# Moving the products of p with w_ple behind the last expert, and applying the gate's 1/rms in the sigmoid

## The edit

The loads of p and w_ple go behind the loads of the first expert's chunks; p, w_ple and the transposed p now lie in YC, and the products in ring chunks 6 and 7. The transposes of p and the eight products stand behind TensorE's loop over the extra items; the transposes of tile 12 stand ahead of the eighth product. Tiles 12 to 15 are transposed unscaled, straight from h, and the sigmoid multiplies its input by 1/rms. The diff:

```diff
--- before.py
+++ after.py
@@ -150,14 +150,14 @@
         scur = scr[:, 2092:2095].bitcast(u32)
         at_most_half = scr[0:1, 2110:2110 + E]
         ahead = scr[:, 2100:2102]
-        pnat = VV[:, 0, 2:4, :].rearrange("p a n -> p (a n)").rearrange("p (j d) -> p j d", j=NT)
-        pT = QK[:, 0, :, :]
+        pnat = YC[:, 0, :].rearrange("p (j d) -> p j d", j=NT)
+        wple_sb = YC[:, 1:3, :]
+        pT = YC[:, 3, :].rearrange("p (k t) -> p k t", k=2)
         gbuf, ubuf, sbuf = XT[:, 0:2, :], XT[:, 2:4, :], XT[:, 4:6, :]
         aT = XT[:, 6:8, :].rearrange("p a (b s) -> p (a b) s", b=4)
         ys = QK[:, 1, :, :]
         xTm = VV[:, 0, 0:2, :].rearrange("p a (b s) -> p (a b) s", b=4)
-        wple_sb = VV[:, 1, :, :].rearrange("p a n -> p (a n)").rearrange("p (k n) -> p k n", k=2)
-        PW = YC
+        PW = ring[:, 6:8, :].rearrange("p a (b n) -> p (a b) n", b=2)
 
         wpg_sb = ring[:, 0:4, :].rearrange("p a (b n) -> p (a b) n", b=2)
         gfin = ring[:, 5, 0:D]
@@ -185,7 +185,7 @@
         dup_ps = bank(4)[:, 0:4].rearrange("p (a t) -> p a t", a=2)
 
         def ple_bank(u):
-            return bank(u % 2 + (6 if u < 5 else 0))
+            return bank(6 + u % 2)
 
 
         V_MIX, V_A, V_B, V_MOE, V_PLE, V_BS = 0, 8, 12, 16, 24, 32
@@ -305,16 +305,15 @@
             sp.wait_ge(S["unit_done"], N_PROJ)
             for c in (8, 9):
                 sp.dma_start(chunk_dst(c), chunk_src(0, c)).then_inc(arrived[c], 16)
-            sp.wait_ge(S["unit_done"], N_SGU)
-            sp.dma_start(pnat, p_v).then_inc(S["p_in"], 16)
-            sp.wait_ge(S["pv_done"], 32)
-            sp.dma_start(wple_sb, wple_v).then_inc(S["wple_in"], 16)
             sp.wait_ge(S["unit_done"], 32)
             for c in (0, 1, 6, 7):
                 sp.dma_start(chunk_dst(c), chunk_src(0, c)).then_inc(arrived[c], 16)
             sp.wait_ge(S["bias_part"], 3)
             for c in (10, 11):
                 sp.dma_start(chunk_dst(c), chunk_src(0, c)).then_inc(arrived[c], 16)
+
+            sp.dma_start(pnat, p_v).then_inc(S["p_in"], 16)
+            sp.dma_start(wple_sb, wple_v).then_inc(S["wple_in"], 16)
 
             def load_item(i, e):
                 for c in range(NCHUNK):
@@ -565,22 +564,12 @@
                 if j >= 1:
                     act.wait_ge(S["xs_ready"], 2 * NT + j)
                     act.dma_start(rows_v[:, j - 1, :], XS[:, (j - 1) % 2, :]).then_inc(xs_stored[j - 1], 16)
-            def ple_evac(u):
-                act.wait_ge(S["pw_done"], u + 1)
-                act.activation(PW[:, u // 2, (u % 2) * 512:(u % 2) * 512 + 512], ple_bank(u), ACT.Copy)\
-                   .then_inc(S["pw_evac"], 1)
-
-            ple_evac(0)
-            ple_evac(1)
             act.wait_ge(S["xs_ready"], 3 * NT)
             act.dma_start(rows_v[:, NT - 1, :], XS[:, (NT - 1) % 2, :]).then_inc(xs_stored[-1], 16)
             act.dma_start(sums_v, h[:, :, :]).then_inc(S["h_stored"], 16)
-            for u in range(2, 5):
-                ple_evac(u)
             act.wait_ge(S["route_step"], step("shift"))
             act.activation(gate4[:, :, :], gate4[:, :, :], ACT.Exp).then_inc(S["gexp_ready"], 1)
-            for u in range(5, 8):
-                ple_evac(u)
+
             def item(i):
                 for c in range(2):
                     act.wait_ge(S["g_ready"], i * 2 + (c + 1))
@@ -612,15 +601,25 @@
                     act.wait_ge(S["ple_ready"], 2 * j + 2)
                 square(h[:, j, :], s, j, junk)
 
+            def ple_evac(u):
+                act.wait_ge(S["pw_done"], u + 1)
+                act.activation(PW[:, u // 2, (u % 2) * 512:(u % 2) * 512 + 512], ple_bank(u), ACT.Copy)\
+                   .then_inc(S["pw_evac"], 1)
+
             def gate_sigmoids(j):
+                act.wait_ge(S["rstd_ready"], POW.index((5, j)) + 1)
                 for c in range(2):
                     k = 2 * j + c
                     act.wait_ge(S["unit_done"], 32 + k + 1)
                     if k >= 2:
                         act.wait_ge(S["ple_ready"], k - 1)
-                    act.activation(sg[:, c, :], bank(4 + c), ACT.Sigmoid).then_inc(S["sg_ready"], 1)
-
-            for j in range(NT):
+                    act.activation(sg[:, c, :], bank(4 + c), ACT.Sigmoid, scale=rstd[:, 5, j:j + 1]).then_inc(S["sg_ready"], 1)
+
+            for u in range(7):
+                ple_evac(u)
+            tail_square(5, 0)
+            ple_evac(7)
+            for j in range(1, NT):
                 tail_square(5, j)
             for j in range(NT):
                 gate_sigmoids(j)
@@ -633,11 +632,15 @@
                 return pe.matmul(dst, lhsT, rhs, start=start, stop=stop, skip_group_check=shared)
 
             def transpose_tile(n):
-                pe.wait_ge(S["xs_ready"], n + 1)
+                if n < 12:
+                    pe.wait_ge(S["xs_ready"], n + 1)
+                else:
+                    pe.wait_ge(sum_in[n - 12], 16)
                 if n >= 2:
                     pe.wait_ge(S["tp_evac"], n - 1)
                 for k in range(KD):
-                    last = pe.transpose(PAIR[n % 2][:, k, :], XS[:, n % 2, k * P:(k + 1) * P], ident[:, :])
+                    rows = XS[:, n % 2, k * P:(k + 1) * P] if n < 12 else h[:, n - 12, k * P:(k + 1) * P]
+                    last = pe.transpose(PAIR[n % 2][:, k, :], rows, ident[:, :])
                 last.then_inc(S["tp_done"], 1)
 
             pe.wait_ge(S["consts"], 5)
@@ -795,38 +798,17 @@
             transpose_tile(7)
             out_projection(2)
             transpose_tile(8)
-
-            pe.wait_ge(S["p_in"], 16)
+            out_projection(3)
+
+            transpose_tile(9)
+            transpose_tile(10)
+            transpose_tile(11)
+            pe.wait_ge(S["tp_evac"], 12)
             pe.wait_ge(S["cb_ready"], NH)
-            for k in range(2):
-                for j in range(NT):
-                    last = pe.transpose(bank(6 + k)[:, j * P:(j + 1) * P], pnat[:, j, k * P:(k + 1) * P], ident[:, :])
-            last.then_inc(S["pT_done"], 1)
-            out_projection(3)
-
-            def ple_product(u):
-                j, c = divmod(u, 2)
-                if u >= 2:
-                    pe.wait_ge(S["pw_evac"], u - 1)
-                for k in range(2):
-                    last = mm(ple_bank(u), pT[:, k, j * P:(j + 1) * P], wple_sb[:, k, c * 512:(c + 1) * 512],
-                              k == 0, k == 1)
-                last.then_inc(S["pw_done"], 1)
-
-            transpose_tile(9)
-            pe.wait_ge(S["pT_ready"], 1)
-            pe.wait_ge(S["wple_in"], 16)
-            for n, us in ((10, (0, 1)), (11, (2, 3, 4))):
-                for u in us:
-                    ple_product(u)
-                transpose_tile(n)
-            pe.wait_ge(S["tp_evac"], 12)
-            pe.wait_ge(S["pw_evac"], 5)
+            pe.wait_ge(S["y_ready"], 32)
 
             pe.wait_ge(S["wr_in"], 16)
             narrow(wr, E, S["lpart_done"], S["lpart_ready"], lg_ps, S["lg_done"])
-            ple_product(5)
-            ple_product(6)
 
             pe.wait_ge(S["route_step"], step("mk"))
             for j in range(NT):
@@ -859,7 +841,6 @@
 
             pe.wait_ge(S["route_step"], step("ext3"))
             mm(xin_ps, extT[:, 2:3].to_broadcast([E, P]), TU[0:E, 0:E], True, True).then_inc(S["xin_done"], 1)
-            ple_product(7)
             transpose_rows(1, item_before=False)
 
 
@@ -980,7 +961,6 @@
                     if f % 2 and f >= behind:
                         last.then_inc(S["chunk_used"], 1)
 
-            pe.wait_ge(S["pw_evac"], 8)
             pe.wait_ge(S["bias_part"], 3)
             with pe.Fori(0, E) as i:
                 kind = pe.value_load(kind_i[0:1, bass.ds(i, 1)], min_val=0, max_val=SMALL)
@@ -997,8 +977,30 @@
                 with pe.If(j < nov):
                     item(j + E, LARGE)
 
+            pe.wait_ge(S["act_ready"], (nov + E) * 2 + 1)
+            pe.wait_ge(S["p_in"], 16)
+            for k in range(2):
+                for j in range(NT):
+                    last = pe.transpose(bank(2 + k)[:, j * P:(j + 1) * P], pnat[:, j, k * P:(k + 1) * P], ident[:, :])
+            last.then_inc(S["pT_done"], 1)
+
+            def ple_product(u):
+                j, c = divmod(u, 2)
+                if u >= 2:
+                    pe.wait_ge(S["pw_evac"], u - 1)
+                for k in range(2):
+                    last = mm(ple_bank(u), pT[:, k, j * P:(j + 1) * P], wple_sb[:, k, c * 512:(c + 1) * 512],
+                              k == 0, k == 1)
+                last.then_inc(S["pw_done"], 1)
+
+            pe.wait_ge(S["pT_ready"], 1)
+            pe.wait_ge(S["wple_in"], 16)
+            pe.wait_ge(S["ys_ready"], nov + (E + 1))
+            for u in range(7):
+                ple_product(u)
+            transpose_tile(12)
+            ple_product(7)
             pe.wait_ge(S["wpg_in"], 16)
-            transpose_tile(12)
             for j in range(NT):
                 if j + 1 < NT:
```

(15 more changed lines are left out.)

## What the kernel has to compute

```python
z = rms_norm(h, g_mix) @ w_in                                # z_a, q, k, v, f
y = concat([rms_norm(spatial_gating(z_a), g_a), rms_norm(forgetting_attention(q, k, v, f), g_b)]) @ w_out
h = h + y
h = h + moe_ffn(rms_norm(h, g_moe), ...)                     # top 4 of 32 experts
gate = sigmoid(rms_norm(h, g_ple) @ w_ple_gate)
h = h + gate * (p @ w_ple)
return rms_norm(h, g_final)
```

## Baseline

| what | value |
|---|---|
| median of 3 runs | 1591.83 us (1590.98 to 1593.63) |
| profiled execution | 1590.15 us, its span 1588.4 us |
| TensorE busy | 1474.2 us (93%) |
| VectorE, ScalarE, GpSimd busy | 419.7, 253.2, 231.6 us |
| chain that ended last | PE 69%, DVE 6%, DMA 5%, issue 3% |
| moved by DMA | 453.51 MB, mean 286 GB/s |

### One profiled run, no edit

How to read it: one execution, slowest core, us unless ns; L and a number is a source line. 1 busy time by engine, 2 the same in 40 slices (tenths; PEclk the granted TensorE clock), 3 DMA queues, 4 the chain that set the end, 5 groups by cost and what they waited for, 6 DMA issues and landing times.

```text
span 1588.4 us, 23173 instructions
## 1 busy us (share of the span) xinstructions
PE 1474.2 (93%) x8575; PEld 564.9 (36%) x8576; DVE 419.7 (26%) x1024; ACT 253.2 (16%) x416; POOL 231.6 (15%) x219
## 2 busy tenths in 40 slices
PE   6999998969999999998999999989999999998877
PEld 3455554442322333233232233332333233323233
DVE  2022444442222222214222222142221222123223
ACT  2121323210110111111110111011111111011111
POOL 1000102210200211111111121111121102111210
PEclk9999999979999999999999999999999999999989
DMA  9300312156998989889999899999999889999811
GB/s 312 136 1 1 82 54 93 47 228 226 387 365 296 387 337 397 327 304 404 402 386 355 292 390 400 363 403 395 390 397 357 311 289 396 343 404 336 319 68 40
DMA packets 139122, 453.51 MB, mean 286 GB/s; under 512 B 21568, under 2 KB 23500, under 8 KB 139000
## 3 DMA queue, kind: packets, MB, share of 16 engines
q1 hardware_dynamic: 117584, 431.94, 70.8%
q0 software_dynamic: 19008, 16.86, 4.8%
q10 hardware_dynamic: 2504, 4.36, 0.7%
HBM read 447.29 MB, written 27.92 MB: 299 GB/s over the span
## 4 chain that ended last, share of the span: by engine, by line
PE 69%; DVE 6%; DMA 5%; issue 3%; POOL 1%; ACT 0%; DVEq 0%; POOLq 0%; ACTq 0%; SPq 0%
PE PS L633 64%; DMA sums<-QK,scr 4%; PE PS L851 2%; PE PS L946 2%; DVE XT L1320 1%; DVE XT L1323 1%; DVE XT L1318 1%; POOL sums L427 1%; PE PS L640 1%; DVE XT L1312 0%; DMA scr<-token_rows,scr 0%; DMA h<-sums 0%; POOL rstd L386 0%; DVE XS L1030 0%; ACT QK L469 0%
## 5 line engine op out<-in xcount | busy, mean ns | idle before, releaser
L633 PE MATMUL PS<-ring,VV 128*32 128x256 f32 (+1 forms) x4096 | 637.4, 499 | 0.0
L633 PE MATMUL PS<-ring,XT 128*32 128x256 f32 (+2 forms) x2496 | 514.7, 521 | 0.0
L633 PEld LDWEIGHTS PS<-ring,VV 128*32 128x32 f32 (+1 forms) x4096 | 161.4, 122 | 426.9 <-issue 420.0
L633 PEld LDWEIGHTS PS<-ring,XT 128*32 128x32 f32 (+2 forms) x2496 | 173.9, 137 | 301.2 <-issue 292.4
L427 POOL DMA_INDIRECT sums<-QK,scr x66 | 103.5, 1567 | 944.1 <-ACT QK L598 895.7
L587 ACT ACTIVATE XT<-XT 128x512 f32<-128x512 f32 x64 | 39.3, 630 | 407.0 <-DVE XT L1312 407.0
L1318 DVE TENSOR_SCALAR XT<-PS 128x512 f32<-128x512 f32 x64 | 43.9, 686 | 196.1 <-PE PS L633 195.9
L1279 DVE TENSOR_SCALAR scr<-PS 128x1 uint32<-128x1 f32 x33 | 5.2, 158 | 337.0 <-PE PS L633 337.0
L590 ACT ACTIVATE XT<-PS 128x512 f32<-128x512 f32 x64 | 36.5, 596 | 308.8 <-PE PS L946 308.8
L946 PE MATMUL PS<-ident,XT 128*128 128x128 f32 x160 | 30.1, 306 | 57.3 <-DVE XT L1323 57.3
L1289 DVE COPY scr<-PS 128x2 f32<-128x2 f32 x32 | 5.1, 160 | 289.1 <-DMA sums<-QK,scr 289.1
(11 more groups left out here) (177 smaller groups left out, 884.0 us busy)
## 6 DMA issues: line engine op xcount, KB each, us to landing
ring<-in_w_gu SPq DMA_DIRECT2D x256, 1024.0 KB, 11.2
ring<-in_w_dn SPq DMA_DIRECT2D x128, 1024.0 KB, 8.0
ring<-in_w_in SPq DMA_DIRECT2D x5, 2048.0 KB, 16.5
ring<-in_w_out SPq DMA_DIRECT2D x2, 2048.0 KB, 14.5
ring<-in_w_ple_gate SPq DMA_DIRECT2D x1, 4096.0 KB, 14.0
h<-in_x SPq DMA_DIRECT2D x4, 512.0 KB, 5.4
token_rows<-XS ACTq DMA_DIRECT2D x4, 512.0 KB, 5.4
sums<-h ACTq DMA_DIRECT2D x1, 2048.0 KB, 17.7
```

Source lines behind the costliest of these rows:

```text
L633: return pe.matmul(dst, lhsT, rhs, start=start, stop=stop, skip_group_check=shared)
```

## A guess before measuring

TensorE was taken to set the pace at both places, on the chain in the prologue and waiting for the sums behind the last expert. 1591.8 - 4.5 (prologue) + 10 (tail) = 1597.3, forecast 1597 us, range 1592.5 to 1600.5 us.

## On the chip

Run time went up by 0.59%.

The changed kernel takes 1597.27 us in the median of 20 runs (1591.1 to 1612.19); the kernel before, in as many runs now, 1589.6 us (1579.93 to 1595.49). The ratio is 1.0059, 95% interval 1.0038 to 1.0079: 6 to 13 us slower, 9.4 us at the middle (the ratio is that of the means; the medians lie 7.7 us apart). Runs of one kernel spread over 15 us and more, so places in the trace are compared by distances from a common event, not by absolute times.

A forecast was written before the change was run, and what follows sets the result against it.

The forecast's parts named there:

- The moved work is not hidden in the wait for the sums: Tail behind the last expert: the skipped loop nearly spends the wait, gate's products start at 1533 us, loss about 10 us.
- The strongest way to the other side: Tail: skipped loop does not hold the products back, they end near 1518, total 1585 us; faster by over 0.2%: chance 0.1.
- The saving in the prologue: Prologue: 9.5 us of transposes and products leave TensorE's chain, 5.5 us comes through, less 1 us; gain about 4.5 us.
- The structural part: Prologue: with the moved work off the chain, tile 11's evacuation follows tile 10's at about 318.5, 5.5 us earlier.
- 1 us for router products at the lower clock: Prologue: TensorE now idles between the tiles' transposes, so 1 us is taken off the gain for slower router products.
- The second half of the change: Tail: the saved scaling and squares lie inside the wait behind the last expert; no separate gain booked.
- The sum: Whole kernel: 1591.8 - 4.5 + 10 = 1597.3, forecast 1597 us; slower by over 0.2% given chance 0.72.

## Looking back

### Why the prediction was right, and where a term was off

**The outcome and its cause.** The change made the kernel 0.59% slower (interval 0.38 to 0.79%). The main cause: the transposes of p and the products with w_ple were put behind the loop over extra items, and TensorE's sequencer walks 15 skipped iterations of it, so that the transposes start only 8.4 us after the last expert's last product. By then the clock is at 1.2 GHz. With these loops left out of the changed kernel it took 1587.6 us, 11.6 us less by the ratios (0.9986 against 1.0059 of the kernel before; the intervals leave about 7 to 16 us), and the gate started 18.2 us behind the last expert in place of 30.3. Of the 12.2 us between these two, 8.4 are the gap, 0.9 the eight transposes of p (1.95 against 1.04 us) and 2.8 the first seven products (15.12 against 12.28 us), both from the lower clock (granted 0.50 until about 1520 with the loops, 1.00 without them). Without the loops the kernel is still no faster than the kernel before: the moved work then fits the wait of before, but not the one that the second half of the change shortens.

**The moved work is not hidden in the wait for the sums.** The prediction read this from the last branch of the loop, at 1511.4 in the trace before, and put the transposes of p at 1511.8, the products at 1515, the gate at 1533 and a loss of about 10 us. The trace after has 1511.4, 1514.7, 1533.3 and a loss of 10.45 us up to the end of the gate's first two units. Each of these came within half a microsecond, the clock too: the products began at the lower one and had the full one back some 6 us later (0.88 over 1520 to 1522). The strongest way to the other side, a loop that does not hold the products back, is what the kernel without the loops does; with them it does not occur. The Trainium skill, page "Perfetto Trace Analysis", section "Sequencer Loop", says that a sequencer pushes an engine's instructions into a queue and executes control instructions itself. The trace agrees, with the loop begun at 1499.7 while the last expert's products run until 1503.0, and the transposes of p behind its last branch.

**The saving in the prologue.** This is the term that was mis-sized. The prediction took 9.5 us of products and transposes off the chain, let 5.5 us of it through, took off 1 us for the clock, and booked 4.5 us. Measured from tile 8's transposes, the gain is 4.6 us at the router's products, 2.9 at the ranks' products, 1.7 at the first gathered rows and 0.26 at the first expert's activations. (It is not a straight way down: at the first expert's first products it is 3.4 us again, because the kernel before spends 2.6 us there for which the profile shows no wait; why, is open.) Single traces of one prologue differ by more than the last figure: with the products in it three kernels took 89.3, 90.7 and 92.1 us to the first expert's activations, without them 89.8, 89.9 and 90.4. The means are 0.65 us apart, in place of the 4.5 us booked. The structural part was right: 4.6 us were there although tile 11's transposes took 1.1 us more. What failed is "1 us for router products at the lower clock". The clock fell near 319 us, some 18 us earlier than before: with the products gone TensorE waits 1.4 and 2.2 us between the router's transposes and 5.9 us ahead of the ranks' products, and apart from short spells the work from tile 11 to the first expert's first products then runs at 1.2 GHz. Router products 3.69 against 1.97 us, ranks 6.19 against 4.84, first gathered rows 1.98 against 1.11, the first expert's first 24 passes 5.28 against 4.61. (Its next 96 took 14.28 against 12.70 us here, but 12.70 in both other traces without the products and 14.12 with useless matmuls in their place, so they are no steady part of it.) That the clock is the cause was shown by leaving p @ w_ple out of the kernel before: the way from tile 8's transposes to the first expert's activations took 89.84 us; with 19 useless matmuls put into the waits it took 85.34 us, 5.35 us less than in the kernel before, with the granted clock at 1.00 over the router's products in place of 0.50. The gain stands already at the first gathered rows: their transposes ended 55.3 us behind the start of tile 8's in the kernel before, 55.5 us with p @ w_ple left out and 48.4 us with the useless matmuls. From there it goes on over VectorE: in all five traces in which TensorE waits for VectorE behind the first expert's first 24 passes, the wait ends 8.4 us after these transposes. The products of before had kept the clock up for the router. The Trainium skill, page "TensorE: Matmul & The Clock Gate", section "What's actually happening", has the array's clock at two levels set by how busy it has lately been. The traces agree in that the same passes come in two lengths a factor of nearly two apart (the router's 1.92 to 1.97 us or 3.64 to 3.69), and in that the useless matmuls bring the shorter ones back.

**The second half of the change** was said to be hidden in the wait. It is: alone it starts the gate 3.2 us sooner (15.4 against 18.7 us behind the last expert), but in the changed kernel the loads of h are issued at 1511.9 us and the products let its transposes start only at 1529.8.

**The sum.** 1597 us was forecast, 1597.27 measured. The hit is closer than the reasoning: it started from 1591.8 us, the median of 3 runs, and the kernel before has 1589.6 us over 20. The start was 2.2 us too high and the step between the medians, 5.5 us forecast and 7.7 us measured, 2.2 us too small; that the two cancel is luck. By the ratio the step is about 9.4 us, and the missing 4 us are the prologue's gain that did not arrive. From the traces it is 10.45 - 0.26 = 10.2 us.

### What to carry to other kernels

A long wait of an engine is only usable from the moment its sequencer gets to the work: look for skipped loops and branches between the last useful instruction and the place where work is to be put, and read when the last branch ends. Work that is taken out of a latency-bound stretch can have been what kept TensorE's clock up there; before its length is booked as a gain, compare what the following small matmuls take at either clock. And compare a moved piece by distances between events in the trace, when single runs spread more than the effect.

### What the runs showed of the hardware that was not expected

- One skipped iteration costs the sequencers very different times. On TensorE 15 of them take from 1499.7 to 1511.1 us, about 0.76 us each, with two branches of 224 and 221 ns in the median; on ScalarE the same loop in the kernel before runs from 1504.4 to 1510.9 us, about 0.44 us each, with branches of 45 and 50 ns. The Trainium skill, page "Advanced Engine Details and Errata", section "Control Flow Timing", gives about 108 ns for a compare-and-branch. Here the measurement decides: about twice that on TensorE and under half on ScalarE.
- Useless matmuls shortened the way to the first expert's activations by 4.5 us (89.84 to 85.34 us), with nothing else changed; six traces without them lie between 89.3 and 92.1 us.
